# Expert gate and up weights stored side by side, loaded by halves of the contraction, or both halves in one transfer

### What does this kernel compute?

```python
def expert_block(args):
    tok, e = args
    xb = x_pad[tok]
    hb = jax.nn.silu(xb @ w_g[e]) * (xb @ w_u[e])     # [.,1024] @ [1024,512], twice
    return hb @ w_d[e]                                 # [.,512] @ [512,1024]
```

### What was edited?

The host stores, for each expert and partition, k 0 to 3 of gate and up one behind the other (a first 16 KB), then k 4 to 7 of both (a second 16 KB). One slot of the ring now holds the first half of gate and up, the next slot the second. The first three experts of a layer load each half in one transfer of 2,048 KB with a semaphore of its own. From the fourth expert on both halves come in one transfer of 4,096 KB (32 KB in a row per partition), issued when all of expert n-3 has been read, and TensorE waits for all of it before the first product. The products, their order and their number stay.

```diff
-        w_gate = [A["w_expert_gate"][l].rearrange("e (p k) f -> p e (k f)", k=KD) for l in range(LAYERS)]
-        w_up = [A["w_expert_up"][l].rearrange("e (p k) f -> p e (k f)", k=KD) for l in range(LAYERS)]
+        w_gu = [A["w_expert_gu"][l].rearrange("e p h n -> p e h n") for l in range(LAYERS)]
         w_down = [A["w_expert_down"][l].rearrange("e p q d -> p e (q d)") for l in range(LAYERS)]
...
-            HALF = SLOT // 2
-
-            def load_part(w, l, e, s, half, landed):
-
-                a = half * HALF
-                sp.dma_start(ring[:, s, a:a + HALF], w[l][:, bass.ds(e, 1), a:a + HALF]).then_inc(landed, 16)
-
-            def load_whole(w, l, e, s, landed):
-                for half in range(2):
-                    load_part(w, l, e, s, half, landed[half])
+            def load_half(l, e, s, half, landed):
+
+                sp.dma_start(ring[:, s, :], w_gu[l][:, bass.ds(e, 1), half, :]).then_inc(landed, 16)
 
             def load_dn(l, e, d, landed):
...
-                    load_whole(w_gate, l, n, g, ld_gu[u])
+                    load_half(l, n, g, 0, ld_gu[u][0])
                     if l == 1 and u == 0:
...
-                    load_whole(w_up, l, n, up, ld_gu[u])
+                    load_half(l, n, up, 1, ld_gu[u][1])
...
                 for n in range(LAG, NE):
                     u = n % LAG
                     g, up = slots(l, u)
-                    for half, freed in enumerate((gu_half[l], ES[l]["gu_done"])):
-                        sp.wait_ge(freed, n - LAG + 1)
-                        load_part(w_gate, l, n, g, half, ld_gu[u][half])
-                        load_part(w_up, l, n, up, half, ld_gu[u][half])
+                    sp.wait_ge(ES[l]["gu_done"], n - LAG + 1)
+                    sp.dma_start(ring[:, g:g + 2, :], w_gu[l][:, bass.ds(n, 1), :, :]).then_inc(ld_gu[u][1], 16)
                     ahead = n + 1 if n < NE - 2 else n
                     if n != NE - 2:
...
             def gate_up(S, n, x, at, landed=None, count=None, half_read=None):
 
                 before(pe, S["hid_ready"], n, 1)
-                both = ring[:, at[0]:at[1] + 1, :].rearrange("p s (k n) -> p k s n", k=KD)
+                halves = [ring[:, a, :].rearrange("p (s k n) -> p k s n", s=2, k=4) for a in at]
                 for k in range(KD):
                     if landed and k % 4 == 0:
-                        pe.wait_ge(landed[k // 4], count)
+                        pe.wait_ge(landed[k // 4], count[k // 4])
                     if landed and k % 4 == 0:
                         pe.wait_ge(S["xT_ready"], 2 * (n // BATCH) + k // 4 + 1)
                     elif k == 0:
                         pe.wait_ge(S["xT_ready"], n + 1)
                     for c in range(Q):
                         last = pe.matmul(bank[0][c * CAP:(c + 1) * CAP, 0:256], x[:, k, :],
-                                         both[:, k, :, c * P:(c + 1) * P], start=(k == 0), stop=(k == KD - 1))
+                                         halves[k // 4][:, k % 4, :, c * P:(c + 1) * P], start=(k == 0), stop=(k == KD - 1))
                     if half_read and k == 3:
                         last.then_inc(half_read, 1)
                 last.then_inc(S["gu_done"], 1)
...
-                    gate_up(S, n, xT[q % 2][:, :, j * CAP:(j + 1) * CAP], (g, up), ld_gu[u], turns * 32, gu_half[l])
+                    gate_up(S, n, xT[q % 2][:, :, j * CAP:(j + 1) * CAP], (g, up), (ld_gu[u] if n < LAG else (ld_gu[u][1],) * 2),
+                            (16 * (l + 1) if n < LAG else turns * 16, turns * 16), gu_half[l])
...
+    w_gu = np.stack([np.asarray(I[n]).reshape(LAYERS, NE, P, 2, 4 * DE) for n in ("w_expert_gate", "w_expert_up")], 4)
...
```

More of the change, by code:

```diff
@@ L353, in body @@
                     before(sp, OS[l]["down_done"], m, 1)
-                    load_whole(w_gate, l, e, g, [ld_over[l]] * 2)
-                    load_whole(w_up, l, e, up, [ld_over[l]] * 2)
+                    load_half(l, e, g, 0, ld_over[l])
+                    load_half(l, e, up, 1, ld_over[l])
                     load_dn(l, e, d, ld_over[l])
@@ L359, in over @@
                 with sp.If(count > CAP):
-                    for half in range(2):
-                        sp.wait_ge(ld_gu[u][half], turns * 32)
+                    sp.wait_ge(ld_gu[u][1], turns * 16)
                     sp.wait_ge(ld_down[n % DLAG], down_turns(l, n))
@@ L366, in over @@
                     sp.wait_ge(OS[l]["down_done"], NE * (ROUNDS - 1))
-                    load_whole(w_gate, l, n, g, [ld_over[l]] * 2)
-                    load_whole(w_up, l, n, up, [ld_over[l]] * 2)
+                    load_half(l, n, g, 0, ld_over[l])
+                    load_half(l, n, up, 1, ld_over[l])
                     load_dn(l, n, d, ld_over[l])
-                    sp.wait_ge(ld_over[l], (NE + 1) * 80)
+                    sp.wait_ge(ld_over[l], (NE + 1) * 48)
             for l in range(LAYERS):
@@ L603, in body @@
                 def body(m, e, r):
-                    pe.wait_ge(ld_over[l], (e + 1) * 80)
+                    pe.wait_ge(ld_over[l], (e + 1) * 48)
                     pe.wait_ge(O["selw_ready"], m + 1)
@@ L617, in after_it @@
                 def after_it():
-                    pe.wait_ge(ld_over[l], (NE + 1) * 80)
+                    pe.wait_ge(ld_over[l], (NE + 1) * 48)
                 for n in range(NE):
@@ L1709, in layout @@
         "x": by_blocks(I["x"]), "w_out_even": by_blocks(I["w_out_even"]), "w_out_conv": by_blocks(I["w_out_conv"]),
-        "w_expert_down": w_down, "ssm_p": ssm_p.reshape(P, 60), "ssm_b": ssm_b.reshape(P, 1280), "ssm_c": ssm_c.reshape(P, 1280), "ssm_bt": ssm_bt.reshape(P, 1280),
+        "w_expert_gu": w_gu.reshape(LAYERS, NE, P, 2, SLOT), "w_expert_down": w_down, "ssm_p": ssm_p.reshape(P, 60), "ssm_b": ssm_b.reshape(P, 1280), "ssm_c": ssm_c.reshape(P, 1280), "ssm_bt": ssm_bt.reshape(P, 1280),
         "gains": gains, "w_router": w_router, "b_router": np.tile(b_router[None], (P, 1, 1)),
@@ L1716, in layout @@
     }
-_BIG = ["w_in_even", "w_glu", "w_expert_gate", "w_expert_up"]
+_BIG = ["w_in_even", "w_glu"]
 def kernel(**inputs):
```

### Where does the old version spend its time?

One profiled execution on the slowest core, in us unless ns is written; L12 is line 12 of the kernel. 1 busy time (PEld: TensorE's weight loads), 2 busy tenths in 40 slices (PEclk: granted clock), 3 DMA queues, 4 the chain that ended last, 5 costly groups with the idle time before them and its releaser, 6 DMA issues.

```text
span 1155.5 us, 20672 instructions
## 1 busy us (share of the span) xinstructions
PE 890.9 (77%) x9324; PEld 542.2 (47%) x9324; DVE 204.7 (18%) x513; ACT 147.4 (13%) x348; POOL 64.9 (6%) x44
## 2 busy tenths in 40 slices
PE   9999998777666667666699998977776667656676
PEld 6666664344333334333378856643334333333333
DVE  7965421000000000000032224100000000000000
ACT  4444211000000000000020002100000000000001
POOL 5970000000000000000000000000000000000000
PEclk9999899788888797888899999988888888988878
DMA  9338899999999999999999616999999999999997
GB/s 352 134 147 358 332 388 422 423 423 422 424 422 422 422 423 422 423 424 422 419 426 419 247 73 243 423 423 423 423 423 423 421 422 423 422 422 423 422 422 287
DMA packets 57422, 440.07 MB, mean 381 GB/s; under 512 B 6512, under 2 KB 8560, under 8 KB 15472
## 3 DMA queue, kind: packets, MB, share of 16 engines
q1 hardware_dynamic: 57328, 438.67, 91.6%
HBM read 437.60 MB, written 1.05 MB: 380 GB/s over the span
## 4 chain that ended last, share of the span: by engine, by line
SPq 58%; PE 24%; DMA 8%; DVE 2%; issue 2%; ACT 0%; DVEq 0%
SPq L318 48%; SPq L325 10%; DMA ring<-in_w_expert_up 8%; PE psum L895 7%; PE psum L559 4%; PE psum L484 2%; PE psum L591 2%; PE psum L863 1%; PE psum L912 1%; PE psum L579 1%; PE psum L729 1%; PE psum L543 1%; PE psum L470 1%; PE psum L530 1%; PE psum L681 0%
## 5 line engine op out<-in xcount | busy, mean ns | idle before, releaser
L559 PE MATMUL psum<-ring,keep 128*32 128x256 f32 x4096 | 330.3, 480 | 235.6 <-issue 123.8
L559 PEld LDWEIGHTS psum<-ring,keep 128*32 128x32 f32 x4096 | 157.7, 132 | 396.4 <-issue 210.1
L1081 DVE TENSOR_TENSOR stage<-stage,psum 128x128 f32<-128x128 f32 x64 | 18.4, 288 | 752.2 <-ACT stage L1448 752.2
L591 PE MATMUL psum<-ring,keep 128*32 128x256 f32 x1504 | 91.1, 382 | 1.3 <-ACT keep L1453 1.3
L1448 ACT ACTIVATE stage<-psum 128x128 f32<-128x128 f32 x64 | 17.8, 278 | 544.9 <-PE psum L559 544.9
L895 PE MATMUL psum<-keep,ring 128*128 128x256 f32 x384 | 83.3, 379 | 0.4 <-DVE keep L1146 0.4
L895 PEld LDWEIGHTS psum<-keep,ring 128*128 128x128 f32 x384 | 72.8, 190 | 10.4 <-issue 0.6
L579 PE MATMUL psum<-stage,keep 32*128 32x256 f32 x1024 | 74.6, 405 | 1.0 <-ACT stage L1459 1.0
L591 PEld LDWEIGHTS psum<-ring,keep 128*32 128x32 f32 x1504 | 44.5, 109 | 41.3 <-issue 17.2
L543 PEld LDWEIGHTS psum<-keep 128*128 128x128 f32 x448 | 55.4, 201 | 15.4 <-issue 15.4
L543 PE MATMUL psum<-keep 128*128 128x128 f32 x448 | 60.7, 291 | 0.1
(11 more groups left out here) (226 smaller groups left out, 612.9 us busy)
## 6 DMA issues: line engine op xcount, KB each, us to landing
ring<-in_w_expert_gate SPq DMA_DIRECT2D x128, 1024.0 KB, 30.5
ring<-in_w_expert_up SPq DMA_DIRECT2D x128, 1024.0 KB, 31.3
ring<-in_w_expert_down SPq DMA_DIRECT2D x46, 2048.0 KB, 32.0
stage<-in_w_expert_down SPq DMA_DIRECT2D x14, 2048.0 KB, 32.2
ring<-in_w_in_conv SPq DMA_DIRECT2D x6, 2048.0 KB, 28.3
ring<-in_w_in_even SPq DMA_DIRECT2D x2, 2048.0 KB, 13.5
ring<-in_w_out_even SPq DMA_DIRECT2D x2, 2048.0 KB, 11.3
stage<-in_w_expert_down SPq DMA_DIRECT2D x8, 512.0 KB, 24.0
```

Of the source, the lines that this page charges most:

```text
L559: last = pe.matmul(bank[0][c * CAP:(c + 1) * CAP, 0:256], x[:, k, :], both[:, k, :, c * P:(c + 1) * P], start=(k == 0), stop=(k == KD - 1))
L591: last = pe.matmul(bank[3][c * CAP:(c + 1) * CAP, 0:256], turned[b][:, f * CAP:(f + 1) * CAP], (first if first is not None and f < 2 else ...
```

### What were the times without the change?

| | |
|---|---|
| median of 3 runs | 1154.94 us (1154.27 to 1155.11) |
| the profiled execution | 1157.26 us, span 1155.5 us |
| granted TensorE clock, mean | 0.888 |
| PE busy | 890.9 us (77%) |
| PE weight load | 542.2 us (47%) |
| moved by DMA | 440.07 MB, mean 381 GB/s |
| gate transfers | 128 of 1,024 KB, median 30.5 us from issue to landing |
| up transfers | 128 of 1,024 KB, 31.3 us |
| down transfers | 46 + 14 of 2,048 KB, 32.0 and 32.2 us |
| 32 of gate and up's matmuls in TensorE's timeline | 1.93 us at the full clock, 3.64 us at the low one (at 1098.27 and 1103.18 us) |
| chain that ended last | SyncE's issue line of gate and up (L318) 48%, PE 24%, SyncE's issue line of down (L325) 10%, landing of up 8% |

### What happened to the run time?

Change in run time: -0.42%.

The changed kernel takes 1150.45 us (median of six runs, 1150.18 to 1150.80) against 1155.22 us (1154.27 to 1156.12): a ratio of 0.9958, 95% interval 0.9945 to 0.9971. That is 4.8 us, or 0.4%, faster. On another chip it took 1149.86 against 1156.59 us, a ratio of 0.9946 (0.9925 to 0.9968).

What follows compares the result with a forecast made beforehand. The prediction took the DMA queue to bound the kernel where the change acts. Longer rows were to gain 13 us and two later waits to cost about 8, for 1149 us, range 1139 to 1160, faster at 0.57.

Steps and rivals of the forecast that it cites:

- The stream bounds, and bunching the matmuls costs nothing in mid layer: Mid layer: DMA full at 422 GB/s, TensorE busy 80 of 120 us, so one landing for gate and up costs nothing.
- A cost per packet, beside its bytes, sets the last few GB/s: Gate and up loads: 24 packets fewer per engine and expert save 0.18 to 0.34 us, 13 us taken over 58 experts.
- The rival: Weight stream: rate belongs to the memory, stays at 422 GB/s, only the costs remain, 1162 us; slower overall had 0.28.
- The lower of its two estimates: DMA packets: some 8 ns of each don't depend on size, from 612 ns for 16 KB and 159 ns for 4 KB.
- the upper, 14 ns: DMA packets: 14 ns of each don't depend on size, from the mixed stream and the 16 KB one.
- The later issue at the head of a layer: Fourth expert's loads: issued 1.7 us later, while the queue is short of work; once per layer, 3 us lost.
- The whole expert behind the last landing: Last expert of each layer: 3.9 us of matmuls, 7 at low clock, follow the landing instead of 1.98; 4 to 8 us lost.
- 13 against 8: Whole kernel: 13 us gained by longer rows against about 8 us lost to the two later waits.

### Why was the prediction right, and what each term measured?

The forecast was 1149 us, faster; measured were 1150.45 us, 0.9958 of the time before (0.9945 to 0.9971). The main cause is the one it named: rows of 32 KB instead of 8 KB make the weight stream, which bounds nearly all of both expert layers, faster, and two later waits give half of that or a little more back.

**The stream bounds, and bunching the matmuls costs nothing in mid layer: held.** The forecast was that TensorE has room to do an expert's gate and up behind one landing. In mid layer the DMA engines stay full (share 1.00 to 1.01), and TensorE is busy 78.8 to 83.4 of 120 us after, 79.8 to 88.2 before.

**A cost per packet, beside its bytes, sets the last few GB/s: held.** The rival was that the rate is the memory's own and would stay at 422 GB/s, with 1162 us. The stream rose to 428.25 GB/s. With the changed waits and order kept and only the rows put back to 8 KB it fell to 422.5 GB/s and the kernel took 1161.76 us, 1.0049 of the time before; with rows of 16 KB, in as many transfers, 426.5 GB/s and 1154.27 us; the changed kernel on the same chip as that one 1149.86 us. That is the number that shows the cause: 11.9 us between rows of 8 and of 32 KB, some two thirds of it (7.5 us) already between 8 and 16 KB, the step that saves two thirds of the packets. The rows of 8 KB ran on another chip than these two, but the expert layers of the traces say the same: 888.2 us for both layers with rows of 8 KB, 876.3 with 32 KB.

A second rival was that the queue, full before the change, no longer fills. With rows of 8 KB put back it fills again, so the time alone doesn't exclude this. The traces do: early in each expert layer, before any issue is held up, that kernel already moves only 421.7 and 422.7 GB/s, where the changed one moves 429.0 and 428.9 in the same stretches; and in one and the same stream before the change a packet of 8 KB takes 312 ns and one of 16 KB 614 (medians), 10 ns less than two of 8 KB. Whether this cost arises in the DMA engine or at the memory that it reads, no run here shows; what was excluded is a rate that doesn't depend on the row.

An expert's 6.29 MB take 14.89, 14.75 and 14.69 us at the three rates; 24 packets fewer per engine save 0.20 us, so a packet of this stream costs 8.3 ns beside its bytes. Over 58 experts it is 11.6 us, where the prediction took 13 from a span of 11 to 20. The lower of its two estimates, 8 ns from short windows of 16 KB and of 4 KB rows, was near (its own figures, 612 and 159 ns, give 7.4); the upper, 14 ns, was too high (the figures give 13). It came from one window of 20 us with the convolution's weights at 428 GB/s, more than a long stretch gives: rows of 16 KB run at 426.5 over four windows of 120 us, and with each packet's bytes spread over its duration that same window comes to 426.7. The figure chosen, 13 us, lay near the measured 11.6 partly by luck: it sat low between one fair estimate and one that was too high.

The Trainium skill, "DMA: Bandwidth & Descriptors", section "Why small descriptors are slow (HBM only)", says that each packet carries a fixed overhead of about 3 cycles inside the engine; its section "Measured (HBM→SBUF, 128 partitions, SWDGE, issued from GpSimd)" gives about 10.5 ns a packet as the floor of small transfers. The runs agree that there is a fixed part, 8.3 ns here by the rates and 10 to 13 by the single packets, so nearer to the second figure; 3 cycles at the 850 MHz that the page has for the fabric would be 3.5 ns, an estimate, and less than half of what was measured. They also show that the cost still counts at rows of 8 KB, where it is 2.7% of the 310 ns that a packet takes (8,192 bytes at a sixteenth of 422.5 GB/s). The same page, section "Where 436 GB/s comes from", puts the ceiling at 435.2 GB/s; the fastest steady stream here, 428.5, lies 1.5% under it.

**The later issue at the head of a layer: right, and about as large as forecast.** The fourth expert's loads wait until all of the first one's gate and up have been read, just when the queue is short of work. Forecast were 1.7 us per layer, 3 in all. With that one expert loaded by halves again, the first half issued 1.8 us sooner, layer 0 took 1.9 us less (435.0 against 436.9) and layer 1 2.3 us less (437.1 against 439.4); against a second trace of the changed kernel it is 1.7 and 1.6 us. The kernel took 1147.94 us, 0.9919 of the time before.

**The whole expert behind the last landing: right in kind, over-sized.** Forecast were 4 to 8 us for both layers. In layer 1 3.69 us of matmuls stand behind the last landing where 1.98 us did, 1.7 us more, at the full clock; the last expert of a layer follows the one before it after 11 us and not 15 (no down matrix lands between them), so TensorE has hardly paused (0.65 us), the granted clock there is 1.00, and the low clock, for which the prediction allowed 7 us in place of 3.9, doesn't come. In layer 0 it is 1.5 us: 12.6 us from the start of the last gate and up to the mixer (570.60 to 583.18) against 11.1 (576.46 to 587.55). With the last two experts by halves the 1.98 us are back and the kernel took 1146.52 us, 0.9908 of the time before.

**The sum.** 11.6 us gained, 3.2 lost behind the last landings (1.7 and 1.5) and 3.3 to 4.2 at the heads of the layers: 4.2 to 5.1 us net, and measured were 4.8 on one chip and 6.2 by the ratio on another. The prediction had 13 against 8, and from 1154.94 us that is 1149.9, not the 1149 that it gave. Both of its sums were a little too large (13 against 11.6, 8 against 6.5 to 7.4), and the errors cancelled in part. The costs alone, measured with the rows put back to 8 KB, were 5.7 us by the ratio and 6.7 by the two layers of that trace.

### What carries over to other kernels?

When the DMA engines are full and the rate is still a few GB/s under what longer rows reach, lay the weights out so that one row of a transfer is as long as the slot allows: the step from 8 to 16 KB brought two thirds of the gain. Bigger transfers also land and are released later, and that is paid only where the stream has no work queued or nothing left to hide it: keep the fine halves for the first refill and for the last one or two pieces before a dependency, and use the large ones between. Each of the two was measured by itself, not both together. A rate read from a short window is less certain than the effect here is large: the changed kernel's windows of 158 to 178 us and 727 to 742 us read 421 and 434 GB/s, where windows of 120 us read 428 to 429.

### What did the runs show of the hardware that wasn't expected?

With gate and up in four transfers of 32 neighbouring partitions each, in rows of 32 KB, the whole stream moved 213 to 216 GB/s instead of 428, with the engines' share at 1.01; the kernel took 1972.80 us. The down matrices beside them, in transfers of 128 partitions, were slowed as well: 1,228 ns in the median for a 16 KB packet against 614 with the changed kernel. The Trainium skill, "SBUF — State Buffer", section "Door 1: The DMA port swizzle (why `[64,N]` ≈ `[32,N]`)", says that 32 or 64 neighbouring partitions reach only 8 of the 16 ports that DMA writes through, with about 218 GB/s as their limit; the run agrees with half the rate for such transfers, though it doesn't show the ports themselves, and adds that the transfers between them don't regain it.

A full queue cost nothing by itself. Before the change SyncE's issues of gate and up made 48% of the chain that ended last; after it none is in the chain. With rows of 8 KB in three transfers the stream moved 421.7 and 422.7 GB/s while no issue was held up and 422.5 GB/s later, when SyncE spent most of its time in held-up issues. The chain named the place where the pressure showed, and the cause was the stream behind it. How soon the queue fills went with the packets and not with the bytes: with rows of 16 KB, in as many transfers and as many bytes, no issue of gate and up took over 1.4 us.
